# Expert loop of a hybrid encoder step: the next expert's gate product set between the up and down products, and the down product in plain float straight from the weight ring

## The chip, the cores and the metric

The kernel runs on one core of a Trainium2 chip. The metric is the time of one execution on the device in microseconds (us). Three runs of the kernel before gave 2166.24 us as their median, 2163.69 us as the fastest and 2171.52 us as the slowest.

## What is computed

One inference step of a one-layer encoder on 304 token rows (16 meta, 256 prompt, 32 sample). A projection, a gated linear recurrence and an mLSTM branch come first and the change leaves them alone. Then comes a mixture of 16 experts, two per token inside one group of four:

```
g_logits = (xf @ w_rg + b_rg).astype(F32)
e_logits = (xf @ w_re + b_re).astype(F32).reshape(-1, N_GROUPS, EXPERTS_PER_GROUP)
...
for e in range(N_EXPERTS):
    hdn = jax.nn.silu(xf @ w_g[e]) * (xf @ w_u[e])
    out = out + gates[:, e:e + 1] * (hdn @ w_d[e]).astype(F32)
```

Model width 2048, expert width 512, all in 32-bit float. Each of an expert's three matrices is 4 MB.

## The kernel before, in words

The five engines run one program each, in order, and meet by semaphores. The expert stage works with slots: 64 rows (`CAP`) for each expert, two experts ("a pair") at a time, 8 pairs in a round (`NPAIR`). As many rounds are made as the fullest expert needs (`nr`, read from `nrounds`); in the profile it is one.

**Units.** Weights come in units of 2 MB: for each expert two of the gate matrix, two of the up matrix, two of the down matrix. The queue of SP loads them into a ring of four slots (`ring`, `w_raw`). Unit number s lies in slot s mod 4, and its load is issued when TensorE has finished unit s - 4 (semaphore `groups_done`). `slot_full[b]` says that a slot has landed.

**Splits.** A product in float is made of rounded parts (fp32r). ScalarE writes the rounded weights of half a unit to one of four buffers (`split_weights`, line 1108, `w_high`), VectorE writes what is left over it into the ring slot (`rest_of_weights`, line 1603, `w_low`). The rows of the tokens and the hidden values are held as two parts too, `xs` in two halves and `hs_high`, `hs_low`.

**Order on TensorE** for each expert e of a pair p: four gate and up units of 16 matmuls of 512 columns (lines 831, 832); for e = 1 then the 16 transposes of the next pair's rows (`gather_transpose`, line 809); 8 small plain float products that put the two halves of gate and up together in `bank[6]` (line 845); then the two down units of 24 matmuls (lines 862 to 864, three for each product).

**Between up and down**: ScalarE copies gate and up out of their banks (`copy_gu`, line 1122), TensorE adds the halves, ScalarE takes the silu (line 1137, with a table load of its own for e = 0), VectorE multiplies (1629) and splits the hidden values (1631, 1633). Only then can the down product start. After it VectorE copies the results out of four banks (line 1643). POOL gathers the rows of the pair after the next (lines 1748, 1750) and stores a pair's results (`slot_out`, 1 MB, line 1759), one after the other.

ScalarE's order in an expert before is: splits of units 1 to 3, `copy_gu` of gate, split of unit 4, `copy_gu` of up, silu, splits of units 5 and 6.

Of the kernel before, what the change touches and what calls it, by code (L numbers as in the profile page):

```python
# [35 lines left out]
def build(nc, A, O):  # L36
# [6 lines left out]
    P = 128  # L43
# [12 lines left out]
    DE = A["w_exp_gate"].shape[3]  # L56
# [40 lines left out]
    with ctx:  # L97
# [80 lines left out]
        nrounds = sb("nrounds", [P, 1], I32)  # L178
# [44 lines left out]
        hs_high = rounded("hs_high", "XG", HALF + UW + 2 * DE + 2 * HC, HC)  # L223
        hs_low = rounded("hs_low", "XG", HALF + UW + 2 * DE + 3 * HC, HC)
# [79 lines left out]
        KIND, INDEX = [o[0] for o in ORDER], [o[1] for o in ORDER]  # L304
        FIRST = {"xr": 0, "gr": DR, "q": C_Q, "k": C_Q + NH * DQK, "v": C_V, "og": C_OG, "mgr": C_MG}
# [49 lines left out]
        xgt_ready = sem("xgt_ready")  # L355
# [24 lines left out]
        h_steps = sem("h_steps")  # L380
# [85 lines left out]
        def _(sp):  # L466
# [63 lines left out]
            n = sp.value_load(nrounds[0:1, 0:1], min_val=1, max_val=MAXR)  # L530


            def pair(q, turn):

                for u in range(4, 12):

                    sp.wait_ge(groups_done, turn * 12 + (G_MOE + u - 3))
                    sp.dma_start(unit_view(u % 4, u % 6), expert_unit(bass.ds(q * 2 + u // 6, 1), u % 6)
                                 ).then_inc(slot_full[u % 4], 16)

            with sp.Fori(0, n * NPAIR - 1) as t:
                pair(t % NPAIR, t)

                for b in range(4):
                    sp.wait_ge(groups_done, t * 12 + (G_MOE + 8 + b + 1))
                    sp.dma_start(unit_view(b, b), expert_unit(bass.ds(((t + 1) % NPAIR) * 2, 1), b)).then_inc(slot_full[b], 16)
            pair(NPAIR - 1, n * NPAIR - 1)

            sp.wait_ge(groups_done, n * (NPAIR * 12) + (G_MOE - 12 + 8 + 1))
            sp.dma_start(unit_view(0, 0), expert_unit(slice(0, 1), 0)).then_inc(slot_full[0], 16)  # L550

            for b in range(4):
                wait_apart(sp, rounds_ready, slot_full[b], n * (NPAIR * 3 * 16) + (LOADS_MOE[b] + (1 if b == 0 else 0)) * 16)
# [3 lines left out]
        def _(pe):  # L557
# [241 lines left out]
            pe.sem_inc(halves_used, 2)  # L799
            pe.wait_ge(rounds_ready, 1)  # L800
            nr = pe.value_load(nrounds[0:1, 0:1], min_val=1, max_val=MAXR)
# [10 lines left out]
            gather_transpose(1)  # L812
            with pe.Fori(0, nr * NPAIR) as p:
                for e in range(2):
                    if e == 0:
                        pe.wait_ge(xgt_ready, p + 1)


                    for u in range(4):
                        ru, c = 6 * e + u, u // 2  # L820
                        if u % 2 == 0:

                            pe.wait_ge(gu_copied, p * 4 + (2 * e + c + 1))
                        for f in range(2):

                            pe.wait_ge(w_rest, p * 24 + (2 * ru + f + 1))
                            w_hi, w_lo = w_high[(2 * ru + f) % 4], half(w_low[ru % 4], f)
                            for k in range(KE):
                                kk = ((u % 2) * 2 + f) * KE + k
                                lhs = xs[:, kk, e, :]  # L830
                                pe.matmul(bank[4 + c][:, 0:DE], lhs, w_hi[:, k, :], start=(kk == 0), stop=False)  # L831
                                last = pe.matmul(bank[4 + c][:, 0:DE], lhs, w_lo[:, k, :], start=False, stop=(kk == KD - 1))  # L832
                            if f == 0:
                                last.then_inc(halves_used, 1)
                        last.then_inc(groups_done, 1)
                    if e == 1:

                        pe.wait_ge(y_out, p * 2 + 2)
                        gather_transpose(p + 2)

                    pe.wait_ge(h_act, p * 2 + (e + 1))
                    for c in range(2):
                        pe.wait_ge(gu_copied, p * 4 + (2 * e + c + 3))
                        for j in range(KE):
                            last = pe.matmul(bank[6][:, (c * KE + j) * CAP:(c * KE + j + 1) * CAP],  # L845
                                             gu[:, c, j * P:(j + 1) * P], add2[:, :], start=True, stop=True)
                    last.then_inc(gu_summed, 1)
                    pe.wait_ge(h_act, p * 2 + (e + 2))
                    if e == 0:
                        pe.wait_ge(y_out, p * 2 + 1)  # L850
                    else:
                        pe.wait_ge(xgt_ready, p + 2)
                    for u in range(2):
                        ru = 6 * e + 4 + u
                        for c in range(2):
                            pe.wait_ge(w_rest, p * 24 + (2 * ru + c + 1))
                            w_hi, w_lo = w_high[(2 * ru + c) % 4], half(w_low[ru % 4], c)
                            k = 2 * u + c
                            hh, hl = hs_high[:, k * CAP:(k + 1) * CAP], hs_low[:, k * CAP:(k + 1) * CAP]
                            for b in range(4):  # L860
                                dst = bank[b][0:CAP, 0:DE]
                                pe.matmul(dst, hh, w_hi[:, b, :], start=(k == 0), stop=False)  # L862
                                pe.matmul(dst, hl, w_hi[:, b, :], start=False, stop=False)  # L863
                                last = pe.matmul(dst, hh, w_lo[:, b, :], start=False, stop=(k == KE - 1))  # L864
                            if c == 0:
                                last.then_inc(halves_used, 1)
                        last.then_inc(groups_done, 1)
# [3 lines left out]
        def _(act):  # L871
# [216 lines left out]

            act.wait_ge(cols_e, 1)
# [4 lines left out]
            act.sem_inc(gu_copied, 2)  # L1094
            act.wait_ge(rounds_ready, 1)
            act.wait_ge(xn2_stored, 16 * 3)
            nr = act.value_load(nrounds[0:1, 0:1], min_val=1, max_val=MAXR)

            def split_weights(p, ru):

                b = ru % 4
                act.wait_ge(slot_full[b], (p * 3 + (ru // 4 + LOADS_MOE[b] + 1)) * 16)
                for c in range(2):
                    if c == 0:
                        act.wait_ge(halves_used, p * 12 + (ru + 1))
                    else:
                        act.wait_ge(groups_done, p * 12 + (G_MOE + ru - 1))
                    act.activation(w_high[(2 * ru + c) % 4], half(w_raw[b], c), ACT.Copy).then_inc(w_split, 1)  # L1108

            def split_rows(p1):  # L1110

                act.wait_ge(rows_t_done, p1)
                for b in range(4):
                    act.activation(xs[:, 4 * b:4 * b + 4, :, 0:CAP],
                                   bank[b][:, :].rearrange("p (k e c) -> p k e c", k=4, e=2), ACT.Copy).then_inc(xs_high, 1)

            def copy_gu(p, e, c):

                act.wait_ge(groups_done, p * 12 + (G_MOE + 6 * e + 2 * c + 2))
                if c == 0:  # L1120
                    act.wait_ge(gu_summed, p * 2 + (e + 1))
# [3 lines left out]
            act.sem_inc(gu_summed, 1)  # L1125
            split_weights(0, 0)
            split_rows(1)
            with act.Fori(0, nr * NPAIR) as p:
                for e in range(2):
                    for u in range(1, 4):  # L1130
                        split_weights(p, 6 * e + u)
                    copy_gu(p, e, 0)
                    split_weights(p, 6 * e + 4)
                    copy_gu(p, e, 1)
                    act.wait_ge(gu_summed, p * 2 + (e + 2))
                    act.wait_ge(h_act, p * 2 + (e + 1))
                    act.activation(sg, bank[6][:, 0:HC], ACT.Silu).then_inc(silu_done, 1)
                    if e == 1:
                        split_rows(p + 2)
                    split_weights(p, 6 * e + 5)  # L1140
                    split_weights(p, 6 * e + 6)
# [10 lines left out]
        def _(v):  # L1152
# [375 lines left out]

            v.memset(gl, 0.0)
            v.memset(el, 0.0)  # L1530
            step(v.memset(rk, 0.0))
            v.wait_ge(logits, 1)
            R = NG + NE
            for i, (t, n) in enumerate(TT):
# [274 lines left out]
```

## Time and profile before

| | |
|---|---|
| median of three runs | 2166.24 us |
| the profiled execution | 2164.15 us, its span 2162.6 us |
| first gate product of the expert stage | 1491.91 us |
| end of the last down product | 2097.5 us |
| a pair of experts, steady | 75.9 us |
| busy share of the span | TensorE 88%, VectorE 58%, ScalarE 46% |
| mean granted TensorE clock | 0.939 |

The profiled execution is 2.1 us below the median. Times in rows count from the start of the span; what lies between span and execution time is 1.5 us.

### The profile page before, as it was taken

What the parts mean: (1) busy time and instruction counts of PE and PEld (TensorE: products, weight loads), DVE (VectorE), ACT (ScalarE), POOL (GpSimd) and SP (SyncE); (2) the same over time, 40 slices, a digit from 0 to 9 for tenths busy, and PEclk for the clock granted to TensorE, in tenths of its full rate; (3) what the DMA queues carried; (4) which work ended last, traced back from release to release, by engine and by line L of the source; (5) the groups of instructions that cost most, each with busy time, mean ns of one, the idle gap of its engine ahead of it and who ended that gap; (6) DMA issues with size and microseconds to landing.
All of it is one profiled execution on the core that took longest, in us unless ns stands there. A gap on an engine that the chain in (4) does not pass through costs nothing.

```text
span 2162.6 us, 27590 instructions
## 1 busy us (share of the span) xinstructions
PE 1905.1 (88%) x11530; PEld 1680.8 (78%) x11530; DVE 1250.0 (58%) x1347; ACT 1000.5 (46%) x927; POOL 98.8 (5%) x188
## 2 busy tenths in 40 slices
PE   4999999999999999988899999864888888888860
PEld 3999999999999999988899999853555555555540
DVE  3764553566555555433333554345887888888763
ACT  4333654453343344342233332205767777777641
POOL 3001001000000000000000000002000000000001
PEclk9999999999999999999999999957998999999985
DMA  6554555454444444555466667614898899889854
GB/s 148 156 156 132 144 146 136 121 148 120 125 133 133 127 125 131 94 148 139 131 159 173 179 173 185 214 47 154 328 404 336 346 373 373 343 342 402 334 203 136
DMA packets 380040, 426.94 MB, mean 197 GB/s; under 512 B 14775, under 2 KB 359675, under 8 KB 363289
## 3 DMA queue, kind: packets, MB, share of 16 engines
q1 hardware_dynamic: 370521, 384.24, 55.1%
q0 software_dynamic: 8080, 34.21, 4.6%
q10 hardware_dynamic: 1344, 7.09, 1.2%
q8 instruction: 76, 1.25, 0.2%
q14 instruction: 19, 0.16, 0.0%
HBM read 410.06 MB, written 15.45 MB: 197 GB/s over the span
## 4 chain that ended last, share of the span: by engine, by line
PE 73%; DVE 10%; DMA 9%; issue 5%; ACT 2%; POOL 1%; DVEq 0%; ACTq 0%; POOLq 0%; SPq 0%
PE bank L574 15%; PE bank L576 15%; PE bank L575 15%; DVE w_low L1603 4%; PE bank L862 3%; DMA ring<-in_w_exp_down 3%; PE bank L863 3%; PE bank L864 3%; PE bank L625 2%; DMA ring<-in_w_proj_rnn 2%; PE bank L729 2%; PE bank L730 2%; PE bank L731 2%; PE bank L831 1%; PE bank L845 1%
## 5 line engine op out<-in xcount | busy, mean ns | idle before, releaser
L1197 DVE TENSOR_TENSOR low<-ring,high 128x2048 fp32r<-128x2048 f32 x171 | 391.9, 2292 | 593.0 <-ACT high L898 592.7
L574 PE MATMUL bank<-x_high,high 128*128 128x304 f32 x2160 | 662.5, 307 | 3.9 <-DVE HB L1446 3.7
L576 PE MATMUL bank<-x_high,low 128*128 128x304 f32 x2160 | 652.4, 302 | 0.0
L898 ACT ACTIVATE high<-ring 128x2048 fp32r<-128x2048 f32 x171 | 327.0, 1913 | 567.6 <-DMA ring<-in_w_in 319.2
L575 PE MATMUL bank<-x_low,high 128*128 128x304 f32 x1904 | 572.7, 301 | 0.0
L1603 DVE TENSOR_TENSOR w_low<-ring,w_high 128x2048 fp32r<-128x2048 f32 x194 | 433.4, 2282 | 67.9 <-ACT w_high L1108 66.8
L1108 ACT ACTIVATE w_high<-ring 128x2048 fp32r<-128x2048 f32 x194 | 363.8, 1913 | 144.1 <-PE bank L864 76.1
L574 PEld LDWEIGHTS bank<-x_high,high 128*128 128x128 f32 x2160 | 406.3, 188 | 9.2 <-DVE low L1197 4.3
L576 PEld LDWEIGHTS bank<-x_high,low 128*128 128x128 f32 x2160 | 406.7, 188 | 0.0
L575 PEld LDWEIGHTS bank<-x_low,high 128*128 128x128 f32 x1904 | 359.1, 189 | 1.4
L831 PE MATMUL bank<-w_high,xs 128*128 128x512 f32 x512 | 211.7, 413 | 27.8 <-DVE w_low L1603 17.6
L832 PE MATMUL bank<-w_low,xs 128*128 128x512 f32 x512 | 201.4, 393 | 0.0
L831 PEld LDWEIGHTS bank<-w_high,xs 128*128 128x128 f32 x512 | 96.5, 188 | 86.7 <-DVE w_low L1603 64.4
L862 PE MATMUL bank<-w_high,hs_high 128*64 128x512 f32 x256 | 114.3, 447 | 49.2 <-DVE xs L1610 34.3
L575 PE MATMUL bank<-hb_rounded,high 128*128 128x304 f32 x512 | 154.8, 302 | 0.0
L863 PE MATMUL bank<-w_high,hs_low 128*64 128x512 f32 x256 | 111.9, 437 | 0.0
L864 PE MATMUL bank<-w_low,hs_high 128*64 128x512 f32 x256 | 110.9, 433 | 0.0
L832 PEld LDWEIGHTS bank<-w_low,xs 128*128 128x128 f32 x512 | 96.8, 189 | 18.0
L862 PEld LDWEIGHTS bank<-w_high,hs_high 128*64 128x64 f32 x256 | 39.1, 153 | 79.8 <-issue 61.2
L729 PE MATMUL bank<-yr_high,high 128*128 128x304 f32 x256 | 80.7, 315 | 18.0 <-DVE HB L1446 11.7
L575 PEld LDWEIGHTS bank<-hb_rounded,high 128*128 128x128 f32 x512 | 96.3, 188 | 0.0
L730 PE MATMUL bank<-xg_rounded,high 128*128 128x304 f32 x256 | 80.0, 312 | 0.0
(352 smaller groups left out, 2109.4 us busy)
## 6 DMA issues: line engine op xcount, KB each, us to landing
ring<-in_w_in SPq DMA_DIRECT2D x120, 1024.0 KB, 5.6
ring<-in_w_exp_gate SPq DMA_DIRECT2D x33, 2048.0 KB, 9.9
ring<-in_w_exp_up SPq DMA_DIRECT2D x32, 2048.0 KB, 7.4
ring<-in_w_exp_down SPq DMA_DIRECT2D x32, 2048.0 KB, 9.2
ring<-in_w_proj_rnn SPq DMA_DIRECT2D x20, 1024.0 KB, 5.9
ring<-in_w_proj_mlstm SPq DMA_DIRECT2D x16, 1024.0 KB, 5.9
ring<-in_w_out SPq DMA_DIRECT2D x16, 1024.0 KB, 6.0
slot_out<-HB POOLq DMA_DIRECT2D x8, 1024.0 KB, 11.9
```

Of the source, the lines that this page charges most:

```text
L574: pe.matmul(dst, hi[:, k, :], rhs_high(k), start=(k == 0), stop=False)
L575: pe.matmul(dst, hi[:, k, :], rhs_low(k), start=False, stop=False)
L576: last = pe.matmul(dst, lo[:, k, :], rhs_high(k), start=False, stop=(k == KD - 1))
L831: pe.matmul(bank[4 + c][:, 0:DE], lhs, w_hi[:, k, :], start=(kk == 0), stop=False)
L832: last = pe.matmul(bank[4 + c][:, 0:DE], lhs, w_lo[:, k, :], start=False, stop=(kk == KD - 1))
L862: pe.matmul(dst, hh, w_hi[:, b, :], start=(k == 0), stop=False)
L863: pe.matmul(dst, hl, w_hi[:, b, :], start=False, stop=False)
L864: last = pe.matmul(dst, hh, w_lo[:, b, :], start=False, stop=(k == KE - 1))
L898: act.activation(high[n % 4], raw[n % 4], ACT.Copy).then_inc(t_split, 1)
L1108: act.activation(w_high[(2 * ru + c) % 4], half(w_raw[b], c), ACT.Copy).then_inc(w_split, 1)
L1197: v.tensor_tensor(low[n % 4], raw[n % 4], high[n % 4].bitcast(F32), ALU.subtract).then_inc(t_rest, 1)
L1603: v.tensor_tensor(half(w_low[ru % 4], c), half(w_raw[ru % 4], c), w_high[(2 * ru + c) % 4].bitcast(F32), ALU.subtract).then_inc(w_rest, 1)
```

## The change

1. On TensorE a unit sequence that runs across experts: up units of an expert (numbers 2, 3), the next expert's gate units (4, 5) with the adding of halves between the two, then the down units (6, 7); then 8, 9 (up of the second expert), 10, 11 (gate of the next pair) and 12, 13 (down). The transposes stand between 8 and 9. Units 0 and 1 of the first pair and the last pair (`tail`) are written outside the loop.
2. The down product takes `hf` (hidden values in plain float) and the ring slot itself in plain float: 8 matmuls for a unit, without `w_high`, `w_low`, `hs_high` and `hs_low`.
3. SP loads in the new order; ScalarE's and VectorE's programs are written out for a pair in a new order.
4. The first unit's split is made before the router's softmax; rows are split for each expert apart; the last unused load and gather are dropped.

```diff
+            def unit(t, j, e, k):
+                sp.wait_ge(groups_done, t * 12 + (G_MOE + j - 1))
+                b = (2 + j) % 4
+                sp.dma_start(unit_view(b, k), expert_unit(e, k)).then_inc(slot_full[b], 16)
...
+            def down(p, s, e):
+                pe.wait_ge(h_act, p(2, e + 2))
+                for u in range(2):
+                    pe.wait_ge(slot_full[(s + u) % 4], p(48, ((s + u) // 4 + LOADS_MOE[0] + 1) * 16))
+                    for c in range(2):
+                        k = 2 * u + c
+                        w = half(w_raw[(s + u) % 4], c)
+                        for b in range(4):
+                            last = pe.matmul(bank[b][0:CAP, 0:DE], hf[:, k * CAP:(k + 1) * CAP], w[:, b, :],
+                                             start=(k == 0), stop=(k == KE - 1))
+                    last.then_inc(groups_done, 1)
+
+            def pair(p, more):
+                gate_up(p, 2, 2, 0, 2)
+                gate_up(p, 3, 3, 0, 3)
+                pe.wait_ge(gu_copied, p(4, 1))
+                gate_up(p, 4, 4, 1, 0)
+                add_halves(p, 0)
+                gate_up(p, 5, 5, 1, 1)
+                pe.wait_ge(y_out, p(2, 1))
+                down(p, 6, 0)
+                gate_up(p, 8, 6, 1, 2)
+                if more:
+                    pe.wait_ge(y_out, p(2, 2))
+                    gather_transpose(p(1, 2))
+                gate_up(p, 9, 7, 1, 3)
+                if more:
+                    pe.wait_ge(gu_copied, p(4, 3))
+                    pe.wait_ge(xs_ready[0], p(1, 2))
+                    gate_up(p, 10, 8, 0, 0)
+                add_halves(p, 1)
+                if more:
+                    gate_up(p, 11, 9, 0, 1)
+                    pe.wait_ge(xs_ready[1], p(1, 2))
+                    down(p, 12, 1)
...
+            def split_half(p, s, q, c):
+                if c == 0:
+                    act.wait_ge(slot_full[s % 4], p(48, (s // 4 + LOADS_MOE[0] + 1) * 16))
+                    if q >= 2:
+                        act.wait_ge(halves_used, p(8, q - 1))
+                elif q >= 2:
+                    act.wait_ge(groups_done, p(12, G_MOE + BEFORE[q] + 1))
+                act.activation(w_high[(2 * q + c) % 4], half(w_raw[s % 4], c), ACT.Copy).then_inc(w_split, 1)
...
+            def silu_of(p, e):
+                act.wait_ge(gu_summed, p(2, e + 1))
+                act.activation(sg, bank[6][:, 0:HC], ACT.Silu).then_inc(silu_done, 1)
+
+            def pair(p, more):
+                split_unit(p, 4, 4)
+                split_half(p, 5, 5, 0)
+                copy_gu(p, 3, 0, 1)
+                split_half(p, 5, 5, 1)
+                split_half(p, 8, 6, 0)
+                split_half(p, 8, 6, 1)
+                silu_of(p, 0)
+                split_half(p, 9, 7, 0)
+                copy_gu(p, 5, 1, 0)
+                split_half(p, 9, 7, 1)
+                if more:
+                    split_half(p, 10, 8, 0)
+                    split_rows(p(1, 2), 0)
+                    split_half(p, 10, 8, 1)
+                    split_half(p, 11, 9, 0)
+                copy_gu(p, 9, 1, 1)
+                if more:
+                    split_half(p, 11, 9, 1)
+                    split_rows(p(1, 2), 1)
+                silu_of(p, 1)
+                if more:
+                    split_unit(p, 14, 10)
+                    copy_gu(p, 11, 0, 0)
+                    split_unit(p, 15, 11)
```

ScalarE before, in the first expert of a pair: from the copy of the gate half through the silu to the next split. `w_high` rows are splits, `XG<-bank 128x128x4` is a copy of gate or up, `XG<-bank 128x256` the silu.

```order
L1122 ACTIVATE XG<-bank 128x128x4 [waits gu_summed]
L1102 ISA
L1105 REGISTER_ALU [waits slot_full0]
L1108 ACTIVATE w_high_54<-ring 128x2048 [waits halves_used]
L1107 REGISTER_ALU
L1108 ACTIVATE w_high_55<-ring 128x2048 [waits groups_done]
L1119 REGISTER_ALU
L1122 ACTIVATE XG<-bank 128x128x4 [waits groups_done]
L1135 REGISTER_ALU
L1137 ACT_TABLE_LOAD [waits h_act]
L1137 ACTIVATE XG<-bank 128x256 [waits gu_summed]
L1105 REGISTER_ALU [waits slot_full1]
```

Two splits (unit 4, which waits for its own slot 0) stand between the two copies, and the silu follows the second copy at once.

ScalarE in the change, in the first expert of a pair: from the copy of up (unit 3) to the silu.

```order
L1162 ACTIVATE XG<-bank 128x128x4 [waits groups_done]
L1131 ACTIVATE w_high_57<-ring 128x2048 [waits groups_done]
L1126 REGISTER_ALU
L1128 REGISTER_ALU [waits slot_full0]
L1131 ACTIVATE w_high_54<-ring 128x2048 [waits halves_used]
L1130 REGISTER_ALU
L1131 ACTIVATE w_high_55<-ring 128x2048 [waits groups_done]
L1166 ISA
L1167 ACT_TABLE_LOAD
L1167 ACTIVATE XG<-bank 128x256 [waits gu_summed]
```

The silu now stands behind three splits, and the last two are those of unit 8, the next in slot 0 after unit 4; the queue stops at `slot_full0` until that unit has landed.

TensorE in the change, from the adding of halves of the first expert to the unit after its down product (rows of the matmuls between are left out where they repeat).

```order
L848 MATMUL bank<-tri,XG 128x64 [waits gu_copied]
L848 MATMUL bank<-tri,XG 128x64 x7
L854 REGISTER_ALU [waits y_out]
L856 ISA [waits h_act]
L861 MATMUL bank<-ring,XG 64x512 [waits slot_full2]
L861 MATMUL bank<-ring,XG 64x512 x7
L861 MATMUL bank<-ring,XG 64x512 [waits slot_full3]
```

Where 24 matmuls stood for a down unit there are 8 now, straight from the ring, behind `h_act`, which VectorE gives after the silu.

## Rows read from the trace of the kernel before

**Rows 1.** Window of one pair: busy us by engine, clock, DMA share, GB/s
```profile
core 0: us, PE busy (x) PEld busy (x) DVE busy (x) ACT busy (x) POOL busy (x), PEclk, DMA share, GB/s
1640.40:1716.10 75.70, 64.37 (x274) 43.42 (x273) 63.10 (x42) 54.12 (x36) 2.21 (x3) 0.93 0.89 362
```
**Rows 2.** Groups of instructions: busy us, mean ns, idle before
```profile
L1603 DVE TENSOR_TENSOR w_low<-ring,w_high 128x2048 fp32r<-128x2048 f32 x194 | 433.4, 2282 | 67.9 <-ACT w_high L1108 66.8
L1108 ACT ACTIVATE w_high<-ring 128x2048 fp32r<-128x2048 f32 x194 | 363.8, 1913 | 144.1 <-PE bank L864 76.1
```
**Rows 3.** Timeline, TensorE around 1615: start us, us
```profile
1615.52 0.50 PE L831 MATMUL bank<-w_high,xs 128*128 128x512 f32 x1
1615.86 0.40 PE L832 MATMUL bank<-w_low,xs 128*128 128x512 f32 x1
1616.09 0.40 PE L831 MATMUL bank<-w_high,xs 128*128 128x512 f32 x1
```
**Rows 4.** Timeline, TensorE in the recurrence: plain float products of 307 columns
```profile
175.42 5.85 PE L625 MATMUL bank<-XG,HB 128*128 128x307 f32 x22
180.87 0.53 PE L574 MATMUL bank<-x_high,high 128*128 128x304 f32 x1
```
**Rows 5.** Timeline: copy, silu and product; transposes and adding of halves
```profile
1660.28 1.05 ACT L1122 ACTIVATE XG<-bank 128x512 f32<-128x512 f32 x1
1661.35 1.28 ACT L1137 ACT_TABLE_LOAD   x1
1662.76 0.38 ACT L1137 ACTIVATE XG<-bank 128x256 f32<-128x256 f32 x1
1663.17 0.42 DVE L1629 TENSOR_TENSOR XG<-XG,bank 128x256 f32<-128x256 f32 x1
...
1695.61 1.91 PE L809 MATMUL bank<-ident,HB 128*128 128x128 f32 x16
1697.35 1.90 PE L845 MATMUL bank<-tri,XG 128*128 128x64 f32 x16
```
**Rows 6.** Timeline, TensorE after an idle stretch (first down unit)
```profile
1664.51 0.68 PE L862 MATMUL bank<-w_high,hs_high 128*64 128x512 f32 x1 [1.79 <-DVE hs_low L1633]
1664.99 0.63 PE L863 MATMUL bank<-w_high,hs_low 128*64 128x512 f32 x1
1668.83 0.44 PE L863 MATMUL bank<-w_high,hs_low 128*64 128x512 f32 x1
1669.34 0.40 PE L862 MATMUL bank<-w_high,hs_high 128*64 128x512 f32 x1
```
**Rows 7.** Timeline of SP's queue, two issues; times to landing of line 538's loads
```profile
1710.65 5.85 SPq L546 DMA_DIRECT2D ring<-in_w_exp_up  x2
...
DMA to landing us min/median/max: 7.1/9.2/14.5
```
**Rows 8.** Timeline of ScalarE: splits that began when their unit landed
```profile
1724.75 3.72 ACT L1108 ACTIVATE w_high<-ring 128x2048 fp32r<-128x2048 f32 x2 [2.67 <-DMA ring<-in_w_exp_up]
1731.74 1.92 ACT L1108 ACTIVATE w_high<-ring 128x2048 fp32r<-128x2048 f32 x1 [2.27 <-DMA ring<-in_w_exp_down]
```
**Rows 9.** Windows of 2.5 us in that stretch, columns as in Rows 1
```profile
1717.50:1720.00 2.50, 2.28 (x11) 1.55 (x9) 2.50 (x3) 2.23 (x2) 0.63 (x1) 1.00 0.77 321
1722.50:1725.00 2.50, 2.40 (x11) 1.51 (x9) 2.50 (x2) 0.25 (x1) 0.00 (x0) 1.00 0.89 338
1727.50:1730.00 2.50, 2.39 (x9) 1.71 (x10) 2.50 (x2) 1.98 (x2) 0.00 (x0) 1.00 1.01 433
```
**Rows 10.** Timeline of POOL: store of a pair's results, and rows gathered
```profile
1719.36 0.63 POOL L1759 DMA_DIRECT2D slot_out<-HB  x1 [54.57 <-DVE HB L1643]
1738.61 1.00 POOL L1750 DMA_INDIRECT HB<-xn_rows,gidx  x1 [5.83 <-DMA gidx<-slot_token]
```
**Rows 11.** Chain of waits, where the stage ends; timeline, where it begins
```profile
1491.91 0.79 PE L831 MATMUL bank<-w_high,xs 128*128 128x512 f32 x1 [3.38 <-DVE xs L1618]
...
2097.53 1.88 DVE HB L1643 x3
```

More of the change, by code:

```diff
@@ new lines, in pair @@
+            def pair(q, turn, after):
+                first, second = bass.ds(q * 2, 1), bass.ds(q * 2 + 1, 1)
+                unit(turn, 2, second, 0)
+                unit(turn, 3, second, 1)
+                unit(turn, 4, first, 4)
+                unit(turn, 5, first, 5)
+                unit(turn, 6, second, 2)
+                unit(turn, 7, second, 3)
+                if after is None:
+                    unit(turn, 8, second, 4)
+                    unit(turn, 9, second, 5)
+                else:
+                    unit(turn, 8, after, 0)
+                    unit(turn, 9, after, 1)
+                    unit(turn, 10, second, 4)
+                    unit(turn, 11, second, 5)
+                    unit(turn, 12, after, 2)
+                    unit(turn, 13, after, 3)
@@ L552, in _ @@
+            with sp.Fori(0, tail) as t:
+                pair(t % NPAIR, t, bass.ds(((t + 1) % NPAIR) * 2, 1))
+            pair(NPAIR - 1, tail, None)
             for b in range(4):
-                wait_apart(sp, rounds_ready, slot_full[b], n * (NPAIR * 3 * 16) + (LOADS_MOE[b] + (1 if b == 0 else 0)) * 16)
+                wait_apart(sp, rounds_ready, slot_full[b], n * (NPAIR * 3 * 16) + LOADS_MOE[b] * 16)
         @block.tensor
@@ L870, in _ @@
+            gather_transpose(1)
+            pe.wait_ge(xs_ready[0], 1)
+            pe.wait_ge(xs_ready[1], 1)
+            gate_up(first, 0, 0, 0, 0)
+            gate_up(first, 1, 1, 0, 1)
+            with pe.Fori(0, tail) as p:
+                pair(lambda m, c: p * m + c, True)
+            pair(lambda m, c: tail * m + c, False)
         @block.scalar
@@ L1144, in _ @@
+            split_unit(first, 1, 1)
+            split_rows(1, 0)
+            split_rows(1, 1)
+            split_unit(first, 2, 2)
+            copy_gu(first, 1, 0, 0)
+            split_unit(first, 3, 3)
+            with act.Fori(0, tail) as p:
+                pair(lambda m, c: p * m + c, True)
+            pair(lambda m, c: tail * m + c, False)
             for i, (t, n) in enumerate(TT):
@@ L1531, in _ @@
             step(v.memset(rk, 0.0))
+            for c in range(2):
+                v.wait_ge(w_split, c + 1)
+                v.tensor_tensor(half(w_low[0], c), half(w_raw[0], c), w_high[c].bitcast(F32), ALU.subtract).then_inc(w_rest, 1)
             v.wait_ge(logits, 1)
@@ new lines, in results_out, with pair @@
+            def results_out(p, s, e):
+                v.wait_ge(groups_done, p(12, G_MOE + s + 1))
+                if e == 0:
+                    v.wait_ge(y_free, p(1, 1))
+                for b in range(4):
+                    last = v.tensor_copy(ysb[0:CAP, e, b * DE:(b + 1) * DE], bank[b][0:CAP, 0:DE])
+                last.then_inc(y_out, 1)
+            def pair(p, more):
+                rest_unit(p, 4, 4)
+                rest_unit(p, 5, 5)
+                rest_half(p, 8, 6, 0)
+                hidden(p, 0)
+                rest_half(p, 8, 6, 1)
+                rest_unit(p, 9, 7)
+                results_out(p, 7, 0)
+                if more:
+                    rest_half(p, 10, 8, 0)
+                    rest_of_rows(p, 8, 0)
+                    rest_half(p, 10, 8, 1)
+                    rest_unit(p, 11, 9)
+                    rest_of_rows(p, 8, 1)
+                hidden(p, 1)
+                if more:
+                    rest_unit(p, 14, 10)
+                    rest_unit(p, 15, 11)
+                    results_out(p, 13, 1)
+                else:
+                    results_out(p, 11, 1)
@@ L1647, in _ @@
+            rest_unit(first, 1, 1)
+            rest_of_rows(first, 0, 0)
+            rest_of_rows(first, 0, 1)
+            rest_unit(first, 2, 2)
+            rest_unit(first, 3, 3)
+            with v.Fori(0, tail) as p:
+                pair(lambda m, c: p * m + c, True)
+            pair(lambda m, c: tail * m + c, False)
             for i, (t, n) in enumerate(TT):
```

231 lines of the change are left out of this document (78 added, 153 removed).

## The prediction

> **What bounds the kernel now.** The change touches only the expert stage, which runs from the first gate product to the last down product, 1491.9 to 2097.5 [rows 11], 605.6 us of the 2162.6. I read the windows first. A pair of experts takes 75.7 us [rows 1]; no engine fills it: VectorE is busy 63.1 us, ScalarE 54.1, the DMA engines 89% at 362 GB/s. Next the timelines of one pair show where TensorE stands still. It waits after each up product while copy, table load, silu and multiply follow one another [rows 5], and its gate and up products run at VectorE's pace of 2.28 us a half unit [rows 2]. Last I read the queue of SP and the landings, since a pair moves twelve units of 2.10 MB, a store and a gather of 1.05 MB each, 27.3 MB; at the 433 GB/s of a full window [rows 9] that is 63 us. So transfers are the next bound, close behind, and whatever waits for a landing matters.
>
> **What the change removes.** Of each expert's twelve splits four go: 4 x 2.28 = 9.1 us of VectorE and 4 x 1.91 = 7.7 us of ScalarE [rows 2]. The copy, the adding and the silu are meant to run beside the next expert's gate units. A pair would then be TensorE's own work.
>
> **What it costs on TensorE.** Matmuls of 512 columns in rounded parts start 0.23 us apart and the first of a half takes 0.34 [rows 3]: 8 x 0.23 + 0.11 = 1.95 for a half unit, 3.9 us for a gate or up unit. Down took 48 x 0.23 = 11.0 us for an expert. Now it is 16 plain float products. The nearest row has 307 columns: 22 records, two for each of 11 products, in 5.85 us [rows 4], of which the last record is some 0.4; the other 5.45 are 21 steps of 0.26, so 0.52 us a product. For 512 columns that is 0.52 x 512 / 307 = 0.865 us, for 16 of them 13.8 us; bounds are 13.2 (5.45 over 11 whole products) and 14.2 (5.85 over 11 with the same scaling). That is +2.8 us an expert, and on the path, since TensorE has nothing else meanwhile.
>
> **What it moves: the wait.** TensorE's order is now units 2, 3, 4, adding, 5, down 6 and 7, then 8, transposes, 9, 10, adding, 11, down 12 and 13. ScalarE is in order, and there the silu of the first expert stands behind both splits of unit 8. Unit 8 goes to the slot of unit 4, so SP asks for it only when TensorE has finished unit 4. The down product of unit 6 thus waits, through the silu, for the landing of a unit which TensorE wants only after 6 and 7. Before, the splits ahead of the silu were of unit 4, asked for when unit 0 was done, three units earlier. In the second expert the silu stands behind the split of unit 11 only, asked for long before.
>
> Now count one pair from the moment at which down 13 ends (t = 0, unit 2 starts).
> - Issues: units 5, 6, 7, 8 are asked for at 0.2, 4, 8 and 12 us, when 13, 2, 3 and 4 are done. During the two down units before, slots came free only every 6.9 us, so there is no backlog that has moved ahead.
> - Landing of 8. The same case with three units stands in the trace: first issue 1710.65 [rows 7], the store of 1 MB in between [rows 10], landings 1724.75 and 1731.74 [rows 8], so 21.1 us for three units and the store. A fourth adds 2.10 MB at 433 GB/s, 4.9 us. I take off 0.7, since the second issue there came late and a window shows 321 GB/s [rows 9]. Landing at 0.2 + 21.1 + 4.9 - 0.7 = 25.5 us.
> - Then two splits 3.83, table load 1.28, silu 0.38, multiply 0.42 [rows 2, 5] and three handovers of 0.05 (the gap between table load, silu and multiply): 6.05. Down starts at 31.6 us. TensorE finished unit 5 at 4 x 3.9 + 2.0 = 17.6: it stands idle 14 us.
> - Down: 13.8 us, and 2.0 for the clock. After an idle stretch ten matmuls are 0.427 apart and then 0.23, the granted clock 1.2 and then 2.4 GHz [rows 6]: 10 x 0.2. To 47.4 us.
> - Units 8 to 11, transposes 1.9 and adding 2.0 [rows 5]: 19.5, to 66.9. Splits for them are ready: ScalarE and VectorE had the idle time for 8 and 9, and follow the rest with 0 to 1 us to spare. Down 12 and 13: 13.8, to 80.7.
>
> So a pair takes 80.7 us against 75.9, the silu's wait giving back more than all that was hidden.
>
> **The sum.** Units 0 and 1 with a cold start 7.8 + 1.8 = 9.6; the first pair has no store ahead, 80.7 - 2.4 = 78.3; six pairs 484.2; the last has no units 10 and 11 and no table load: 30.3 + 15.8 + 7.8 + copy, adding, silu and multiply 4.1 + 13.8 = 71.8. Together 643.9 us against 605.6: +38.3. The start: rows split for each expert apart, +0.7. The first unit's splits move ahead of the softmax, where VectorE and ScalarE wait for TensorE's router products: nothing, and were that cover gone, 4.2 us. The extra vector operation for `tail` and the second load of a register: 0.2 each at most. The gather and the load that are dropped at the end were waited for by nobody. Sum +39 on the profiled 2164.15: 2203.2. The median lies 2.1 above that execution, so **2205 us**.
>
> **A rule against a row.** Unit loads alone reach 433 GB/s in a full window [rows 9]. The Trainium skill (HBM Reference, Specifications) gives a core an effective share of about 358 GB/s, and says that a core that streams alone measures well above it. By 358 the four units and the store would take 26.4 us, the landing would be some 3 us later than mine, and the sum about 2230 us (an estimate from that page). This trace, with one core at work, does not agree with the lower figure; the row decides.
>
> **The rivals.**
> 1. *The landing is cheap* (0.09). If the store gives way and the four units move without a pause, unit 8 lands at 0.2 + 2.2 + 4 x 4.9 = 22.0 us (2.2: what the shortest landing of one unit, 7.1 us [rows 7], has beyond 4.9). A pair is 77.2, the stage 8 x 3.5 shorter than forecast: 2177. Without the clock's 2.0 as well, 2161. Against it: windows with the store in them show 321 and 338 GB/s.
> 2. *The order works* (0.07; the other side). If TensorE need not stand still, a pair is 8 x 3.9 + 4.0 + 1.9 + 27.6 = 64.7 us, just over the 63 of the transfers; the stage is 9.6 + 7 x 64.7 + 57 = 519.5, and the time 2164.15 - 86 + 0.7 + 2.1 = 2081. It decides at a landing of unit 8: at 11.5 us (17.6 - 6.05) nothing is left of the wait, and up to about 20.6 the change still gains. For it: copy, table load, silu and multiply [rows 5] do get gate units beside them, and VectorE no longer sets the pace. Against it: four units in 11.5 us would be 730 GB/s, and even 20.6 is under the 22.0 above.
> 3. *Transfers slower* (0.08). The gather is issued 19.3 us behind the store [rows 10]; with the store near t = 3 that is t = 22, before unit 8 has landed, and some 3 us at half the rate cost 1.5. The fourth unit at the 338 GB/s of a window with the store in it [rows 9] takes 6.2 us instead of 4.9, and the 0.7 isn't saved. Landing 3.5 later, 8 x 3.5: 2233.
> 4. *A second wait* (0.06). Down 12 needs the silu of the second expert, behind the last split, rows and a copy; I count less than 1 us to spare. If it is late by 2 us: 7 x 2 = 14, 2219.
> That the down product might not be plain float at all is excluded by the order's rows, which show one product for three.
>
> **How the numbers follow.** My forecast has 0.70. A measurement of this kernel can tell about 0.5%, 11 us, from no change. Slower: forecast, 3 and 4, 0.84. Within: rival 1, 0.09. Faster: 0.07. The bounds of the down product move the forecast by 16 x -0.6 and 16 x 0.4, to 2195 and 2211. The range takes these in and reaches into rival 1, to 2172, and to the edge of rival 3, 2230.
>
> **What would show it.** In the trace after: down's products in two records each, 0.43 us apart, 8 a unit, 13.8 us an expert. ScalarE's split of the first expert's third unit group idle before it, ended by the DMA of an up unit, 5 us or more each pair; TensorE idle 12 to 16 us before the down product of each first expert, none before that of the second; granted clock 1.2 GHz behind that gap. Pairs 80 to 82 us apart on the queue of SP, VectorE near 45 us a pair. I am wrong if pairs come under 76 us, if the silu is not preceded by a landing, or if the gap stands at another product.

## The result, and the profile after

The changed kernel takes 2210.87 us (median of four runs, 2206.6 to 2213.39), the kernel before 2165.41 us on the same chip: a ratio of 1.0203, 95% interval 1.0176 to 1.0229. It is slower by 45.5 us (2%). The profiled execution took 2213.39 us with a span of 2211.9.

The window view of one steady pair, beside [rows 1]:
```profile
core 0: us, PE busy (x) PEld busy (x) DVE busy (x) ACT busy (x) POOL busy (x), PEclk, DMA share, GB/s
1668.60:1749.80 81.20, 65.64 (x242) 38.13 (x241) 44.32 (x35) 38.93 (x32) 2.20 (x3) 0.89 0.82 335
```
Per pair, VectorE is busy 18.8 us less and ScalarE 15.2 less, TensorE is busy 1.3 us more, and the pair is 5.5 us longer. The work that went had been hidden beside other work; what came instead is a wait. The groups of the page name it, beside [rows 2]:
```profile
L1668 DVE TENSOR_TENSOR w_low<-ring,w_high 128x2048 fp32r<-128x2048 f32 x126 | 285.0, 2289 | 200.4 <-ACT w_high L1131 200.1
L1131 ACT ACTIVATE w_high<-ring 128x2048 fp32r<-128x2048 f32 x128 | 241.2, 1917 | 289.6 <-DMA ring<-in_w_exp_up 161.0
L861 PE MATMUL bank<-ring,XG 128*64 128x512 f32 x512 | 242.1, 634 | 116.4 <-DVE XG L1686 116.4
```
One split costs what it did; there are 126 instead of 194. TensorE now stands 116.4 us before the down product (L861), for the multiply by the silu (L1686), and ScalarE stands 161.0 us for loads of up units. So read the queue of ScalarE in one pair:
```profile
1678.97 1.93 ACT L1131 ACTIVATE w_high<-ring 128x2048 fp32r<-128x2048 f32 x1
1694.95 3.71 ACT L1131 ACTIVATE w_high<-ring 128x2048 fp32r<-128x2048 f32 x2 [14.05 <-DMA ring<-in_w_exp_up]
1698.67 1.28 ACT L1167 ACT_TABLE_LOAD   x1
1699.97 0.38 ACT L1167 ACTIVATE XG<-bank 128x256 f32<-128x256 f32 x1
```
and that of TensorE:
```profile
1700.94 16.44 PE L861 MATMUL bank<-ring,XG 128*64 128x512 f32 x32 [15.56 <-DVE XG L1686]
1717.31 0.50 PE L836 MATMUL bank<-w_high,xs 128*128 128x512 f32 x1
...
1735.90 4.51 PE L861 MATMUL bank<-ring,XG 128*64 128x512 f32 x10
```
The silu needs nothing but the added halves. TensorE made them before unit 5, and was done with unit 5 too at 1685.38. The silu runs at 1699.97, since both splits of unit 8 are ahead of it and unit 8 landed at 1694.95. TensorE, done with unit 5, stands 15.56 us (11.05 in the first pair, 14.3 to 16.0 in the six others). The second expert's down product (1735.90) has no wait.

Why the landing is late stands in the queue of SP (each row joins two issues: units 4 and 5, 6 and 7, 8 and 9) and in POOL's:
```profile
1662.11 7.03 SPq L541 DMA_DIRECT2D ring<-in_w_exp_gate  x2
1672.63 3.96 SPq L541 DMA_DIRECT2D ring<-in_w_exp_down  x2
1679.75 5.99 SPq L541 DMA_DIRECT2D ring<-in_w_exp_up  x2
```
```profile
1672.72 0.64 POOL L1842 DMA_DIRECT2D slot_out<-HB  x1 [57.25 <-DVE HB L1694]
1686.50 0.58 POOL L1831 DMA_DIRECT2D gidx<-slot_token  x1 [13.13 <-issue]
1692.90 0.99 POOL L1833 DMA_INDIRECT HB<-xn_rows,gidx  x1 [5.83 <-DMA gidx<-slot_token]
```
When unit 8 is asked for at 1679.75, half of what was asked for before it is still to move: units 5, 6, 7 and the store are 7.3 MB, and the first two windows below hold 3.4 MB. The windows up to the landing, and then through the gap, beside [rows 9]:
```profile
1668.60:1672.60 4.00, 4.00 (x19) 3.31 (x19) 3.41 (x5) 3.07 (x2) 0.00 (x0) 1.00 0.74 254
1672.60:1679.00 6.40, 6.40 (x30) 5.31 (x29) 5.29 (x3) 4.68 (x5) 0.64 (x1) 1.00 0.96 372
1679.00:1684.00 5.00, 5.00 (x31) 4.18 (x30) 3.79 (x2) 1.89 (x2) 0.00 (x0) 1.00 1.02 429
1684.00:1690.00 6.00, 1.38 (x7) 0.79 (x5) 0.00 (x0) 0.00 (x0) 0.58 (x1) 0.91 1.01 430
1690.00:1694.90 4.90, 0.00 (x0) 0.00 (x0) 0.00 (x0) 0.00 (x0) 0.99 (x1) 0.50 1.00 428
...
1694.90:1700.90 6.00, 0.00 (x0) 0.00 (x0) 2.81 (x3) 5.38 (x4) 0.00 (x0) 0.50 0.92 389
1700.90:1705.90 5.00, 4.96 (x6) 1.43 (x7) 4.59 (x3) 4.58 (x3) 0.00 (x0) 0.50 0.01 5
1705.90:1710.90 5.00, 5.00 (x13) 1.63 (x12) 2.10 (x1) 0.00 (x0) 0.00 (x0) 0.99 0.00 0
```
From 1679 the DMA engines are full at 428 to 430 GB/s until the landing: the queue in front of unit 8 is real traffic. And behind the gap there is nothing at all to transfer (5 and 0 GB/s): unit 9 was asked for at 1685.41, and no other slot comes free until TensorE has finished unit 6, at 1710.75. 10 us of bandwidth go unused, and the next loads start late; in this pair TensorE waits for none of them.

### The profile page after: what moved, and what is told of

Same layout as the page of the kernel before. It is cut to its first block, busy times and chain, and to the rows that moved or that the text cites. A ratio compares the mean times of both kernels' runs of the same rounds, so it can differ in the third digit from the quotient of the medians.

```text
span 2211.9 us, 26662 instructions
## 1 busy us (share of the span) xinstructions
PE 1916.6 (87%) x11258; PEld 1640.6 (74%) x11258; DVE 1093.4 (49%) x1278; ACT 870.2 (39%) x887; POOL 97.5 (4%) x186
## 4 chain that ended last, share of the span: by engine, by line
PE 79%; DMA 10%; DVE 4%; ACT 3%; issue 2%; POOL 1%; DVEq 0%; ACTq 0%; POOLq 0%
PE bank L589 15%; PE bank L591 14%; PE bank L590 14%; PE bank L861 10%; DMA ring<-in_w_exp_up 6%; PE bank L836 5%; PE bank L837 4%; PE bank L640 2%; DMA ring<-in_w_proj_rnn 2%; PE bank L744 2%; PE bank L745 2%; PE bank L746 2%; ACT w_high L1131 1%; PE bank L692 1%; DMA ring<-in_w_out 1%
## 5 line engine op out<-in xcount | busy, mean ns | idle before, releaser
L589 PEld LDWEIGHTS bank<-x_high,high 128*128 128x128 f32 x2160 | 407.3, 189 | 10.4 <-DVE low L1259 5.5
L1668 DVE TENSOR_TENSOR w_low<-ring,w_high 128x2048 fp32r<-128x2048 f32 x126 | 285.0, 2289 | 200.4 <-ACT w_high L1131 200.1
L1131 ACT ACTIVATE w_high<-ring 128x2048 fp32r<-128x2048 f32 x128 | 241.2, 1917 | 289.6 <-DMA ring<-in_w_exp_up 161.0
L861 PE MATMUL bank<-ring,XG 128*64 128x512 f32 x512 | 242.1, 634 | 116.4 <-DVE XG L1686 116.4
L861 PEld LDWEIGHTS bank<-ring,XG 128*64 128x64 f32 x512 | 73.4, 147 | 277.1 <-issue 277.1
L836 PE MATMUL bank<-w_high,xs 128*128 128x512 f32 x512 | 207.0, 404 | 6.4 <-issue 3.9
L836 PEld LDWEIGHTS bank<-w_high,xs 128*128 128x128 f32 x512 | 97.2, 190 | 44.5 <-issue 15.5
L837 PEld LDWEIGHTS bank<-w_low,xs 128*128 128x128 f32 x512 | 97.3, 190 | 18.7
L590 PEld LDWEIGHTS bank<-hb_rounded,high 128*128 128x128 f32 x512 | 96.3, 188 | 0.0
L1694 DVE COPY HB<-bank 64x512 f32<-64x512 f32 x64 | 39.5, 674 | 91.6 <-PE bank L861 91.6
L746 PE MATMUL bank<-yr_high,low 128*128 128x304 f32 x256 | 80.6, 315 | 0.0
```

What stands on the lines that cost most here:

```text
L589: pe.matmul(dst, hi[:, k, :], rhs_high(k), start=(k == 0), stop=False)
L590: pe.matmul(dst, hi[:, k, :], rhs_low(k), start=False, stop=False)
L836: pe.matmul(dst, xs[:, kk, e, :], w_hi[:, k, :], start=(kk == 0), stop=False)
L837: last = pe.matmul(dst, xs[:, kk, e, :], w_lo[:, k, :], start=False, stop=(kk == KD - 1))
L861: last = pe.matmul(bank[b][0:CAP, 0:DE], hf[:, k * CAP:(k + 1) * CAP], w[:, b, :], start=(k == 0), stop=(k == KE - 1))
L1131: act.activation(w_high[(2 * q + c) % 4], half(w_raw[s % 4], c), ACT.Copy).then_inc(w_split, 1)
```

## The experiments

Each run is set against the kernel before as timed together with it: 2165.49 us for silu_first, plain_old_order, late_store and half_down, 2164.54 for the two silu_results runs and old_order_half_down, 2162.30 for the two gather_ahead runs. "Stage" is the time from the first gate product to the end of the last down product in the profiled execution, which leaves out how the untouched layers ahead of it vary. It is 605.0 us before and 646.2 after: the last down product of the kernel before ends at 2096.88, and the 2097.5 of its table is the start of a copy behind it [rows 11].

| run | median us | ratio to before (95%) | stage us |
|---|---|---|---|
| the change | 2210.87 | 1.0203 (1.0176 to 1.0229) | 646.2 |
| silu_first | 2135.65 | 0.9861 (0.9844 to 0.9877) | 571.3 |
| plain_old_order | 2176.03 | 1.0051 (1.0034 to 1.0069) | 613.9 |
| late_store | 2190.57 | 1.0123 (1.0106 to 1.0140) | 624.9 |
| half_down | 2134.29 | one run | 571.5 |
| silu_results | 2115.43 | 0.9783 (0.9759 to 0.9808) | 547.8 |
| silu_results_late | 2198.95 | 1.0174 (1.0144 to 1.0203) | 632.8 |
| old_order_half_down | 2110.24 | 0.9752 (0.9734 to 0.9771) | 544.0 |
| gather_ahead | 2109.25 | 0.9755 (0.9729 to 0.9780) | 546.2 |
| gather_ahead_late | 2116.90 | 0.9785 (0.9753 to 0.9817) | 554.9 |

### silu_first: is it the place of the silu on ScalarE's queue?
```diff
+                silu_of(p, 0)
                 split_half(p, 8, 6, 0)
                 split_half(p, 8, 6, 1)
-                silu_of(p, 0)
...
+                hidden(p, 0)
                 rest_half(p, 8, 6, 0)
-                hidden(p, 0)
```
The silu moves on ScalarE and its multiply (`hidden`) on VectorE, both ahead of unit 8's halves.

> The change, but on ScalarE the silu of a pair's first expert stands ahead of both splits of unit 8, and on VectorE its multiply ahead of the first split's rest. Nothing else moves. Theory (TensorE waits for the landing of unit 8 through the silu): the 15.5 us of idle time ahead of the first expert's down product goes, with the 1.2 GHz stretch behind it. Unit 8 lands some 26 us into the pair, while down 6 and 7 run to 31.4, so little of the wait comes back at unit 8; some comes back at units 9 to 11, whose loads now queue behind it. A pair of 67 to 72 us for 81.3, about 2120 us (2105 to 2145). Rival (the loss is the plain float down product, or the transfers as a whole): the idle time moves to another product, pairs stay at 79 or more, 2195 to 2211 us.

Measured 2135.65 us: 75.2 us below the change, 29.8 below the kernel before. The queue of ScalarE in one pair:
```profile
1658.91 1.93 ACT L1131 ACTIVATE w_high<-ring 128x2048 fp32r<-128x2048 f32 x1
1660.86 1.28 ACT L1167 ACT_TABLE_LOAD   x1
1662.15 0.38 ACT L1167 ACTIVATE XG<-bank 128x256 f32<-128x256 f32 x1
1674.59 3.71 ACT L1131 ACTIVATE w_high<-ring 128x2048 fp32r<-128x2048 f32 x2 [12.05 <-DMA ring<-in_w_exp_up]
```
ScalarE waits for the landing nearly as long as in the change (12.05 against 14.05 us), but the silu no longer stands behind it. TensorE's waits from 1520 on (us in all, times, longest):
```profile
PE bank L824 <- DVE HB L1694: 40.1, 7, 7.0
...
PE bank L861 <- DVE XG L1686: 1.0, 1, 1.0
```
The wait before the down product fell from 116.4 to 1.0 us. A new one of 40.1 stands before the transposes, which need the banks of the down product: on VectorE the copies that empty them are behind the rests of unit 9, whose split waits for a landing. That is the same fault one step on. It can account for the 16 us by which the run is above what I gave as likeliest, 2120: silu_results below, which mends it, gains 20.2.

### late_store: does the store of results delay the landing?
```diff
                 pool.wait_ge(y_out, p * 2 + 3)
+                if more:
+                    pool.wait_ge(slot_full[0], p * 48 + (3 + 2 + LOADS_MOE[0] + 1) * 16)
...
```


> The change, but POOL starts the 1 MB store of a pair's results only when unit 8 of the next pair has landed. Theory (the store goes ahead of that landing and costs it 1.05 MB at 433 GB/s, the gather behind it some more): the landing comes 2.4 to 3.5 us earlier in a pair and the pair is shorter by as much, 7 times: 2183 to 2196 us. Rival (the landing is set by latency or by the issue of unit 8, not by bytes): unchanged, 2205 to 2213 us.

Measured 2190.57 us, 20.3 less than the change and inside the theory's range. TensorE's wait in this run:
```profile
PE bank L861 <- DVE XG L1686: 92.3, 9, 12.7
```
The sum fell from 116.4 to 92.3 us, 3.4 for each of the seven pairs that have a store ahead, and the longest from 16.0 to 12.7. The store in front of unit 8 costs that much; its bytes alone would be 2.4 (an estimate: 1.05 MB at 429 GB/s), and what makes up the rest is not separated.

### half_down: is the gap a fixed moment?
Only the first half of each down unit is multiplied (`for c in range(1)`); half of the down product is left out of the computation.

> The change with half the down product left out: of each down unit only the first half of its rows is multiplied, 8 plain float products for an expert instead of 16. Theory (both down products stand on the path): 6.9 us an expert go, but unit 4's and 5's loads then start closer together and unit 8 lands some 3.5 us later in the pair: a pair 81.3 - 13.8 + 3.5 = 71, about 2130 us (2115 to 2145). Rival (TensorE's own work in the down product lies beside the transfers, which bound the pair): above 2180 us.

Measured 2134.29 us (one run), close to what the theory gave, and a stage 74.7 us shorter. Of the 110 us that TensorE saves (16 x 6.9) a third does not come off. The gap is still there, `PE bank L861 <- DVE XG L1686` with 96.3 us for 116.4, and gate products now wait 35.8 us for rests of weights and 6.0 for rests of rows, 2.3 and none in the change. Cutting the work beside which nothing can be hidden helps; it does not remove the gap.

### plain_old_order: the plain down product alone
The kernel before with the plain product from the ring and without the splits of down units, its order kept:
```diff
-                                pe.matmul(dst, hh, w_hi[:, b, :], start=(k == 0), stop=False)
-                                pe.matmul(dst, hl, w_hi[:, b, :], start=False, stop=False)
-                                last = pe.matmul(dst, hh, w_lo[:, b, :], start=False, stop=(k == KE - 1))
+                                last = pe.matmul(bank[b][0:CAP, 0:DE], hf[:, k * CAP:(k + 1) * CAP], w[:, b, :],
+                                                 start=(k == 0), stop=(k == KE - 1))
...
-                    split_weights(p, 6 * e + 4)
...
-                    split_weights(p, 6 * e + 5)
```


> The kernel before with one part of the change: the down product in plain float from the ring, without its splits, in the old order of units and with the old place of the silu. Theory (the product's price is 2.8 us an expert, and it takes VectorE off the path): an expert is 15.6 for four units, 1.0 for half the transposes, 4.3 from the last up product to the down product, 13.8 down and about 1 for the clock, 35.7 us for 37.9 before: about 2130 us (2120 to 2160). Rival (the plain float product is what makes the change slow): 2165 plus 45, about 2210 us.

A miss: 2176.03 us, 46 above what I expected and slower than the kernel before by 0.5%. I had counted 15.6 us for an expert's four gate and up units, as if they got faster with the splits that were dropped. They take 17.8 (1649.72 to 1667.52), as before (17.9, 1640.43 to 1658.32). ScalarE's queue in one pair, then VectorE's:
```profile
1638.71 3.71 ACT L1106 ACTIVATE w_high<-ring 128x2048 fp32r<-128x2048 f32 x2
1651.87 3.73 ACT L1106 ACTIVATE w_high<-ring 128x2048 fp32r<-128x2048 f32 x2 [9.45 <-PE bank L832]
1658.94 3.72 ACT L1106 ACTIVATE w_high<-ring 128x2048 fp32r<-128x2048 f32 x2 [3.34 <-DMA ring<-in_w_exp_up]
```
```profile
1649.83 2.48 DVE L1635 COPY HB<-bank 64x512 f32<-64x512 f32 x4 [10.56 <-PE bank L860]
1652.23 13.29 DVE L1600 TENSOR_TENSOR w_low<-ring,w_high 128x2048 fp32r<-128x2048 f32 x6
```
Beside the down product ScalarE stands 9.45 us for TensorE to have used a gate half (L832): only four split halves have a place, so no more than the next two gate units can be split ahead. VectorE then makes six rests without a pause, 13.29 us for 1652.23 to 1665.52, and TensorE follows at that pace. The first two of the six need not be there: their halves were split by 1642.42 (the row at 1638.71), but on VectorE the copies of results stand in front of them, and these wait 10.56 us for the down product to end. So the limit of four places is one part of the cause; another is once more a ready step behind one that waits, and the runs do not separate the two. This order with the two rests ahead of the copies was not tried. The time freed by dropped splits lies idle beside the down product, and the product itself is longer: 15.64 us in this pair's first expert, against 13.1 in the kernel before (1664.51 to 1677.63).

### old_order_half_down: what of that is on the path?
The same, with half of each down unit multiplied; half of the down product is left out.

> The old order with the plain down product, as in plain_old_order (2176.03 us), with only the first half of every down unit multiplied: 16 instead of 32 products per expert, about 6.9 us of TensorE less, 97 us over 14 experts. Left out of the computation: half of the down product. Theory A (in the old order the down product stands alone between the two experts' gate and up products, and VectorE and ScalarE, held by the two halves that may be split ahead, lie idle beside it): nearly all of it comes off, 2085 us, 2075 to 2105. Theory B (the landings of the next units, 108 us of TensorE's and ScalarE's waits in plain_old_order, set the pace): the next units are no sooner there, at most 40 us come off, 2136 to 2165.

Measured 2110.24 us. The stage shrinks by 69.9 of 110 us (the expectation counted 14 of the 16 experts): 4.4 of 6.9 us per expert, between the two theories and nearer to A. The rest turns into waits for rests (`PE bank L831 <- DVE w_low L1600`, 14.4 us in plain_old_order, 52.9 now). Both experiments together say that in this order the plain product is mostly on the path, while the work that it saves on VectorE and ScalarE did not shorten the gate and up products.

### silu_results: the same fault on VectorE
silu_first, and `results_out(p, 7, 0)` moved ahead of `rest_unit(p, 9, 7)`.

> The kernel with silu ahead of both splits of unit 8 (2135.65 us; 71.7 us per pair), and besides VectorE copies out the results of the first expert's down product (four copies, 2.5 us) ahead of the rests of unit 9 instead of behind them. In that kernel the transposes wait 7.0 us per pair for these copies, which stand behind a subtraction whose half lands late. Theory (the next place where an in-order queue holds a ready step behind a landing): unit 9's rests are ready 6 us before TensorE gets to them, so the pair shortens by 4 to 6 us, to 66 to 68, and seven pairs take 25 to 40 off: 2105 us, 2095 to 2115. Rival (loads bound by now): the landing of units 9 and 10 takes the wait over, TensorE stands the same time before unit 9, and at most 2 us per pair go: 2122 to 2136.

Measured 2115.43 us, 20.2 below silu_first and just past the upper end of what the theory gave. The rival, at most 2 us a pair, is out. Instead of 40.1 us for the copies the transposes now wait for gathered rows:
```profile
PE bank L824 <- DMA HB<-xn_rows,gidx: 12.9, 5, 4.2
```

### silu_results_late: the store held back again


> The same, and the store of the experts' results is held until a unit of the next pair has landed, as in the run late_store. There it took 3.3 us off each wait for the up unit and 20 us in all, when silu stood behind that landing. Theory (the store costs time only where something waits for the landing that it delays): with silu ahead of the split the wait is gone, so holding the store changes little against the kernel without it: within 8 us of it. Rival (the store takes bandwidth from loads on which TensorE still waits elsewhere): 12 to 20 us below it.

Both theories missed by far: 2198.95 us, 83.5 above silu_results. POOL's queue in one pair, then TensorE's transposes:
```profile
1681.30 0.63 POOL L1844 DMA_DIRECT2D slot_out<-HB  x1 [60.92 <-DMA ring<-in_w_exp_up]
1692.10 0.58 POOL L1831 DMA_DIRECT2D gidx<-slot_token  x1 [10.17 <-issue]
1698.73 2.25 POOL L1833 DMA_INDIRECT HB<-xn_rows,gidx  x1 [6.05 <-DMA gidx<-slot_token]
```
```profile
1706.41 3.67 PE L824 MATMUL bank<-ident,HB 128*128 128x128 f32 x16 [13.74 <-DMA HB<-xn_rows,gidx]
```
I had held the store and forgotten what is behind it: the gather of the next rows, which POOL issues only when the store has landed, 17.4 us after it here. From 1520 on TensorE's waits for rows come to 95.5 us, against 12.9 in silu_results. In late_store the store was held too, but the gap and the down product behind it covered the delay: the gather went at 1697.30 and the transposes, at 1711.22, had no wait.

### gather_ahead and gather_ahead_late: the gather before the store
```diff
                 if more:
-                    pool.wait_ge(rows_gathered, (p + 1) * 16)
-                    pool.wait_ge(rows_t_done, p + 1)
-                    gather(p + 1, p + 2)
+                    pool.wait_ge(rows_gathered, (p + 2) * 16)
+                    pool.wait_ge(rows_t_done, p + 2)
+                    gather(p + 2, p + 3)
                 pool.wait_ge(y_out, p * 2 + 3)
```
The gather ahead of the loop and the loop's end are fitted to this. gather_ahead_late is the same with the store held as in late_store.

> The kernel of silu_results (2115.43 us), in which the transposes wait 4 to 5 us per pair for gathered rows: on POOL's queue the gather stands behind the store of the pair before and its landing, and is issued about 20 us after the store, near t = 20. Now the gather of the rows after next is issued right behind the transposes that free its place, some 30 us before the store. Theory (POOL is one more in-order queue that holds a ready step): the wait for rows (15.1 + 12.9 us in the table of waits) goes, 3 to 4 us per pair: 2090 us, 2080 to 2100. Rival (the rest of unit 9 or its landing is no sooner there): TensorE waits the same time one step later, 2108 to 2118.

> The same, with the store held until a unit of the next pair has landed. In silu_results_late this hold cost 84 us, which neither theory expected; the trace shows the gather issued behind the held store and the transposes waiting 124 us for rows. Theory (the hold itself is harmless, all of the loss was the gather behind it): with the gather ahead of the store the hold changes the time by less than 10 us against gather_ahead. Rival (the hold costs by itself: the results' copies wait until the store has landed and frees their place, 39 us of VectorE in silu_results_late): 15 us or more above gather_ahead.

gather_ahead is the fastest complete kernel of this study, 2109.25 us, but only 6 us below silu_results, 4 when each is taken against its own kernel before, with overlapping intervals (its stage is 1.6 us shorter): the rival's result. One pair, and TensorE's waits:
```profile
1663.85:1731.00 67.15, 64.17 (x241) 37.38 (x240) 43.61 (x34) 38.99 (x32) 7.12 (x3) 1.00 0.99 404
```
```profile
PE bank L836 <- DVE w_low L1668: 13.4, 9, 2.5
PE bank L836 <- DVE xs L1679: 10.9, 7, 1.6
```
The wait for rows (12.9 us) is gone, and all of it is back at gate products, for rests of weights and rows: 13.4 and 10.9 us, against 4.5 and 6.6 in silu_results. TensorE is busy 64.17 of 67.15 us and the DMA engines 99%: both are nearly full. Whether another order would win something of the remaining 3 us was not tried. With the gather out of its way, holding the store costs 7.6 us instead of 83.5, as the theory of that run had it; the transposes then wait 11.4 us for the copies of results, which is the rival's mechanism at a smaller size.

## Why the prediction was right

It said 2205 us and slower; it was 2210.87. The mechanism came as forecast. That the sum is so close is in part luck, since terms that were off by 1 to 3 us cancel. Step by step, in the pair from t = 0 at 1668.6:

- **The mechanism.** A landing ahead of the silu on ScalarE's queue: shown by silu_first, where moving the silu and its multiply ahead of that landing, and nothing else, takes 75 us off.
- **Units 2, 3, 4, adding, 5.** Forecast 17.6 us, measured 16.8 (TensorE idle from 1685.38). The term took 3.9 for each unit; most ran in 3.7.
- **Landing of unit 8.** Forecast 25.5, measured 26.35 (1694.95). The last 16 us ran at 429 GB/s, which agrees with the full window of [rows 9]; the first 10.4 us ran at 254 and 372. By the 358 GB/s that the Trainium skill (HBM Reference, Specifications) gives as a core's share I had estimated a landing at some 28.5. The trace stays with the row, and with that page's remark that a core streaming alone measures well above its share.
- **Landing to down product.** Forecast 6.05, measured 5.99 (1694.95 to 1700.94). TensorE idle 15.56 against 14: the two differences before add up (0.8 earlier at the wait, 0.8 later from it).
- **Down product.** Plain float: 512 records for 256 products, two for each. Forecast 13.8 and 2.0 for the clock, measured 13.88 where TensorE came without a pause (1735.90 to 1749.78), and 2.5 more behind the gap (1700.94 to 1717.31). The granted clock was 0.50 of full speed, 1.2 GHz, for the last 11 us of the gap and the first 5 of the product, then 0.99. The term for the clock was a fifth too small in this pair; over the six middle pairs the product behind the gap took 15.6 to 16.9 us. What the prediction set it against, 11.0 us for the old down product, was too low: that one too started behind an idle stretch and took 13.1 in the first expert of a pair (1664.51 to 1677.63) and 12.4 in the second (1703.54 to 1715.97). The sum does not use it.
- **Units 8 to 11, transposes, adding.** Forecast 19.5, measured 18.6 (1717.31 to 1735.90), no wait in it. Rival 4, a late second silu, did not come.
- **The pair.** Forecast 80.7, measured 81.2 here, one of the longer ones, and 80.4 in the mean of five (issues at 1629.53 and 2031.73). VectorE 44.3 us a pair against 45.
- **The stage.** 643.9 forecast, 646.2 measured. Units 0 and 1 with the first pair took 90.4 us against 87.9, with two waits for rests (1.62 and 0.70) in them; the six pairs 481.6 against 484.2; the last pair 74.2 against 71.8. In that last pair the second down product took 15.5 us, not 13.8: it comes behind two short waits, the granted clock was 0.65 in its first 4.6 us, and the prediction had no term for the clock there.
- **Start and end.** +0.7 forecast; the profiled span has +6.9 ahead of the stage and +1.2 behind it. 5.2 of the 6.9 are there already when the last layer before the router ends (its last group on VectorE starts at 1394.61 before, at 1399.85 in the change). They are not the change's: silu_results and gather_ahead, with the same code up to there, have 1393.88 and 1393.12. From that group to the first gate product the kernel before takes 97.3 us, and the change, silu_results and gather_ahead take 98.9, 99.0 and 99.3: 1.6 of the 6.9 are the change's, and the term was too small by a us. The medians differ by 45.5 us, the stages by 41.2.

The price of a plain float product was taken from 307 columns [rows 4] by the ratio of columns; 13.88 us for 16 products is 0.868 each, against 0.865. A rounded product takes 0.23 [rows 3], so plain is 3.8 times that. The Trainium skill (FP8 and Floating Point Precision, TensorE Precision Notes) has true FP32 in four passes through the array; the ratio is near that.

What the prediction did not see is how near the good version was. Its rival 2 put the order without the wait at 2081 us, and made that depend on the landing of unit 8 (17.6 - 6.05). silu_first shows that the landing need not be earlier: there it comes at t = 26.0 (1674.59, in a pair that starts at 1648.60), and it only must not stand before the silu. With three queues put right the pair is 67.2 us against the 64.7 of that rival, and the time 2109. What keeps the other 2.5 us a pair (the waits for rests and rows in gather_ahead) was not tried.

## What to carry to other kernels

When a reorder lets an engine run ahead, list for each in-order queue what stands in front of the step that the path needs, and when the thing that each of these waits for is *asked for*, not only when it is wanted. A step whose inputs are there goes ahead of any that waits for a transfer. Here the same fault stood on ScalarE, VectorE and POOL, worth 75 us, 20 us and next to nothing (1.6 us of the stage), and each one showed only when the one before was mended; POOL's had a large price, 83.5 against 7.6 us, only once the store was held. Before dropping work from an engine, look whether what remains may use the time; without another place to split into, it may not.

## What the runs showed that was not expected

- A store of 1 MB held back gained 20 us, lost 84 or lost 8, in three kernels that differ only in the order of three queues. The price of a transfer's place belongs to what is behind it.
- In the old order the plain down product frees 9.7 us of VectorE per expert (43.68 us busy in a pair for 63.10) and makes the kernel 0.5% slower (1.0034 to 1.0069).
- In the pair shown the DMA engines stand empty for 10 us after the gap (5 and 0 GB/s at 1700.90 to 1710.90): one late landing also delays the loads that follow it, though TensorE waited for none of them in that pair.
